# v projected for all tokens ahead of the tile loop, i and g per tile in three fp32r products

### What is the reference?

```python
h = rmsnorm(x, norm1) * (1 + sc1) + sh1
q, f_pre, i, g, v = split(h @ w_in)              # five panels of 512 columns
o_a, S = hgrn2_mix(q, f_pre, i, g, lb, hgrn_norm, S0)   # recurrence over tokens, gate silu(g)
o_b, new_hist = pool_mix(v, hist, start, w_pool, pool_scale)  # trailing means of v, windows 2/4/8/16
x = x + g1 * (concat(o_a, o_b) @ w_out)
h2 = rmsnorm(x, norm2) * (1 + sc2) + sh2
x = x + g2 * moe(h2)                             # top 4 of 32 experts
y = rmsnorm(x, final_norm)
```

### What was edited?

v is projected like f and q, as a third panel after them, over the chunks in the order 2, 3, 0, 1: the split h of chunks 0 and 1 is reloaded from DRAM. To that end h is stored in both its parts, and v goes to DRAM and is loaded per tile. The weights of i and g are split once into a buffer `ig`, and per tile i and g are formed by three fp32r products from the split h tile `hT2`. The last three eighths of g stand behind the router's transposes. The loads of later w_ada panels and of w_out are placed anew, and w_i and w_g are loaded again for the sample tokens, which keep fp32 products for i and g.

```diff
+        SWEEP = (2, 3, 0, 1)
+        UNITS = [(c, panel, m) for c in range(CHUNKS) for panel in range(2) for m in range(H)] + [(c, 2, m) for c in SWEEP for m in range(H)]
...
+            def load_v(t):
+                sp.wait_ge(s["carried"], t + 1)
...
+                sp.dma_start(vx[:, :, HIST:HIST + P], rows.rearrange("p (h n) -> p h n", h=H)).then_inc(s["v_in"], 16)
...
-            def project_v(t, src):
-                for m in range(H):
-                    for kt in range(KT):
-                        last = pe.matmul(X3[:, m * P:(m + 1) * P], w_v[:, kt, m * P:(m + 1) * P], src[:, kt * P:(kt + 1) * P],
-                                         start=(kt == 0), stop=(kt == KT - 1))
-                last.then_inc(s["v_mm"], 1)
-
-            def rows(bank, w, src, name):
-                for kt in range(KT):
-                    last = pe.matmul(bank[:, :], src[:, kt * P:(kt + 1) * P], w[:, kt, :], start=(kt == 0), stop=(kt == KT - 1))
-                last.then_inc(s[name], 1)
+            def rows(bank, j, kts):
+                for kt in kts:
+                    hh, hl = (hT2[:, kt, part, :] for part in range(2))
+                    wh, wl = (ig[:, j, part, kt, :] for part in range(2))
+                    pe.matmul(bank[:, :], hh, wh, start=(kt == 0), stop=False)
+                    pe.matmul(bank[:, :], hh, wl, start=False, stop=False)
+                    last = pe.matmul(bank[:, :], hl, wh, start=False, stop=(kt == KT - 1))
+                if kts[-1] == KT - 1:
+                    last.then_inc(s[("i_mm", "g_mm")[j]], 1)
...
                 mix(t, P, LV)
+                pe.wait_ge(s["gs"], t + 1)
                 pooling(t, P)
-                pe.wait_ge(s["gs"], t + 1)
-                pe.wait_ge(s["hT_in"], t * 16 + 16)
-                project_v(t + 1, hT)
+                pe.wait_ge(s["hT_in"], t * 16 + 32)
+                rows(X3, 0, range(KT))
                 transpose_o(t, P)
                 pe.wait_ge(s["pool_y"], t + 1)
-                rows(X2, w_i, hT, "i_mm")
+                rows(X2, 1, range(KT - 3))
...
                     route_rows(t - 1, P)
-                pe.wait_ge(s["vx"], t + 2)
-                rows(X3, w_g, hT, "g_mm")
+                rows(X2, 1, range(KT - 3, KT))
...
-            pe.wait_ge(s["w_v_in"], 48)
-            project_v(0, x)
+            for n in range(BLOCKS_FQ, len(UNITS)):
+                block_fqv(n)
+            pe.wait_ge(s["hT_in"], 16)
+            pe.wait_ge(s["ig_hi"], KT)
+            pe.wait_ge(s["ig_lo"], KT)
+            rows(X3, 0, range(KT))
             pe.wait_ge(s["modt"], BEFORE)
-            pe.wait_ge(s["w_i_in"], 32)
-            rows(X2, w_i, x, "i_mm")
-            pe.wait_ge(s["vx"], 1)
-            pe.wait_ge(s["w_g_in"], 16)
-            rows(X3, w_g, x, "g_mm")
+            rows(X2, 1, range(KT))
+            pe.wait_ge(s["u"], len(UNITS))
             tile(0, 0)
...
+            def keep_u(n):
+                c, panel, m = UNITS[n]
+                N = width(c)
+                dve.wait_ge(s["u_mm"], n + 1)
+                dve.wait_ge(s[f"u_out{n % USLOTS}"], stored(n % USLOTS, n))
+                dve.tensor_copy(ust[:, n % USLOTS, 0:N], u_ps[n % 4][:, 0:N]).then_inc(s["u"], 1)
```

More of the change, by code:

```diff
@@ L113, in mixing @@
         pdense, ident = keep["pdense"], keep["ident"]
-        ada_w, fq = keep["ada_w"], keep["fq"]
+        ada_w, fq, ig = keep["ada_w"], keep["fq"], keep["ig"]
         w_out, spare = keep["w_out"], keep["spare"]
@@ L119, in mixing @@
         w_rt = sb("w_rt", [P, KT, E])
+        with nc.sbuf_tensor("hT2", [P, KT, 2, P], F32R) as hT2:
+            pass
         mul1, add1, gate1, mul2, add2 = (sb(n, [P, D]) for n in ("mul1", "add1", "gate1", "mul2", "add2"))
@@ L185, in mixing @@
             ust = at_ahead("ust", [P, USLOTS, 2 * P + NS])
+        f, q, k, lf, b, eb, kend, dk = (sb(n, [P, HW]) for n in ("f", "q", "k", "lf", "b", "eb", "kend", "dk"))
         xr = sb("xr", [P, D])
         h2 = sb("h2", [P, D])
-        hT = sb("hT", [P, KT * P])
-        f, q, k, lf, b, eb, kend, dk = (sb(n, [P, HW]) for n in ("f", "q", "k", "lf", "b", "eb", "kend", "dk"))
+        mixT = sb("mixT", [P, KT * P])
+        v, gs = sb("v", [P, HW]), sb("gs", [P, HW])
+        S = sb("S", [P, HW])
+        lev = [sb(f"lev{i}", [P, HW]) for i in range(2)]
+        vx = sb("vx", [P, H, HIST + P])
+        pw1 = sb("pw1", [P, H * NB * (HIST + TS - 1)])
+        pw2 = sb("pw2", [P, (H - 1) * (HIST + P - 3)])
+        A = sb("A", [P, HW])
+        hTs = sb("hTs", [P, KT * NS])
+        rows_s = sb("rows_s", [P, HW])
         qb = q
[L192 to L195, removed]
         kT = dk
@@ L214, in mixing @@
         wada = [ada_w[:, j, :, :] for j in range(EARLY)] + [w[:, :, :] for w in (w_g, w_v, w_i, w_g)]
-        wada += [halves_spare[:, p % 2, :, :] for p in range(BEFORE, len(PANELS))]
+        halves_out = w_out[:, :, :].rearrange("p k n -> p (k n)").rearrange("p (j k n) -> p j k n", j=2, k=KT)
+        wada += [(halves_spare[:, 0, :, :], halves_out[:, 1, :, :])[p % 2] for p in range(BEFORE, len(PANELS))]
         bada = [gate1[0:NC, j * 512:(j + 1) * 512] for j in range(2)] + [w[:, :] for w in bada_e]
@@ L242, in mixing @@
                   "v": v, "gs": gs, "o": o, "kT": kT, "mixT": mixT, "pw": (pw1, pw2), "ss": ss, "rs": rs}
-        sample = {**quarters(1, 0, ("f", "q", "k", "lf")), **quarters(1, 1, ("b", "eb", "dk", "kend")),
-                  **quarters(1, 2, ("lev0", "lev1", "A", "wd")), **quarters(1, 7, ("row0",)),
+        sample = {**{n: rows_s[:, i * P:(i + 1) * P] for i, n in enumerate(("f", "q", "k", "lf"))}, **quarters(1, 1, ("b", "eb", "dk", "kend")),
+                  **quarters(1, 2, ("lev0", "lev1", "A", "wd")),
                   "v": strip(1, 3), "gs": strip(1, 4), "o": strip(1, 5), "kT": strip(1, 6), "mixT": w_v[:, 7, 0:KT * NS],
@@ L277, in mixing @@
         BLOCKS_FQ = 2 * H * CHUNKS
+        SWEEP = (2, 3, 0, 1)
+        UNITS = [(c, panel, m) for c in range(CHUNKS) for panel in range(2) for m in range(H)] + [(c, 2, m) for c in SWEEP for m in range(H)]
+        F_DONE, AGAIN = BLOCKS_FQ - H, BLOCKS_FQ + 3 * H
         u_ps = (L0, L1, X0, X1)
@@ L296, in stored @@
         def stored(j, before):
-            return sum(32 if p // (2 * H) == CHUNKS - 1 else 16 for p in range(j, before, USLOTS))
+            return sum(32 if UNITS[p][0] == CHUNKS - 1 else 16 for p in range(j, before, USLOTS))
         block = ctx.enter_context(nc.Block())
@@ L371, in _, with refill @@
             load_in(w_g, 3, "w_g_in")
[L372 to L375, removed]
+            for j in range(2):
+                sp.wait_ge(s[f"hT_out{j}"], 32 * CHUNKS // 2)
+            def refill(c, done):
+                sp.wait_ge(s["u_mm"], done)
+                for n in (2 * c, 2 * c + 1):
+                    part, at = part_of(n, P)
+                    sp.dma_start(part[:, :, :, at:at + P].bitcast(F32), scratch["hT"][n]).then_inc(s["h_back"], 16)
+            refill(0, BLOCKS_FQ + H)
+            sp.dma_start(hT2[:, :, :, :].bitcast(F32), scratch["hT"][0]).then_inc(s["hT_in"], 16)
+            sp.wait_ge(s["h_back"], 32)
+            refill(1, BLOCKS_FQ + 2 * H)
+            sp.wait_ge(s["u_mm"], AGAIN)
             for j in range(USLOTS):
-                sp.wait_ge(s[f"u_out{j}"], stored(j, BLOCKS_FQ))
-            sp.wait_ge(s["hT_out"], 16 * (TILES + 1))
+                sp.wait_ge(s[f"u_out{j}"], stored(j, AGAIN))
+            sp.wait_ge(s["hTs_out"], 16)
             sp.sem_inc(s["ready"], 1)
@@ L387, in load_hT @@
             def load_hT(t):
-                sp.dma_start(hT[:, :], scratch["hT"][t] if isinstance(t, int) else scratch["hT"][bass.ds(t, 1), :, :].rearrange("o p n -> (o p) n")).then_inc(s["hT_in"], 16)
+                sp.dma_start(hT2[:, :, :, :].bitcast(F32), scratch["hT"][t] if isinstance(t, int) else scratch["hT"][bass.ds(t, 1), :, :, :, :].rearrange("o p k u n -> (o p) k u n")).then_inc(s["hT_in"], 16)
+            def load_v(t):
+                sp.wait_ge(s["carried"], t + 1)
+                rows = scratch["fq"][2, t] if isinstance(t, int) else scratch["fq"][2, bass.ds(t, 1), :, :].rearrange("o p n -> (o p) n")
+                sp.dma_start(vx[:, :, HIST:HIST + P], rows.rearrange("p (h n) -> p h n", h=H)).then_inc(s["v_in"], 16)
             def residual(t):
@@ L413, in _ @@
             load_q(0)
-            for p in range(BEFORE, BEFORE + 2):
-                panel(p)
+            panel(BEFORE)
+            sp.wait_ge(s["u_mm"], len(UNITS))
+            for j in range(USLOTS):
+                sp.wait_ge(s[f"u_out{j}"], stored(j, len(UNITS)))
+            sp.sem_inc(s["ready"], 1)
+            panel(BEFORE + 1)
+            load_v(0)
+            w_out_view = a["w_out"][0].rearrange("(k p) n -> p k n", p=P)
+            sp.dma_start(w_out[:, 0:KT // 2, :], w_out_view[:, 0:KT // 2, :]).then_inc(s["w_out"], 16)
+            next_f(0)
+            sp.wait_ge(s["g_mm"], 1)
             load_hT(1)
-            next_f(0)
```

(160 more changed lines are left out.)

16 lines of the change are left out of this document (4 added, 12 removed).

### Where does the old version spend its time?

The page is one execution under the profiler, slowest core; times in us unless marked ns, Lnnn a source line. Parts: engine busy times, 40 slices in busy tenths (PEclk is TensorE's granted clock), DMA queues, the critical chain, the costliest instruction groups (busy, mean ns, idle before and its releaser), DMA issues.

```text
span 2171.2 us, 38517 instructions
## 1 busy us (share of the span) xinstructions
PE 2052.3 (95%) x11913; PEld 1505.2 (69%) x11947; DVE 1530.3 (70%) x2050; ACT 1283.7 (59%) x1717; POOL 767.4 (35%) x997
## 2 busy tenths in 40 slices
PE   6998999999958999999999999999999999999995
PEld 4896666666647676676676667877686677787552
DVE  4533456666868687677786669978796797898557
ACT  3532443334316576676675667867676686878544
POOL 3224345555722232222241313433233232334124
PEclk8999999999969999999999999999999999999997
DMA  9767511211368788798886779999899899999765
GB/s 349 238 219 270 171 49 49 68 53 52 91 220 318 257 322 291 281 347 317 280 325 234 286 263 379 389 332 356 287 375 335 294 345 336 354 375 390 247 217 182
DMA packets 154531, 572.26 MB, mean 264 GB/s; under 512 B 22560, under 2 KB 41773, under 8 KB 120165
## 3 DMA queue, kind: packets, MB, share of 16 engines
q1 hardware_dynamic: 127405, 511.87, 62.6%
q0 software_dynamic: 25520, 56.53, 10.4%
q10 hardware_dynamic: 1552, 3.13, 0.5%
HBM read 521.36 MB, written 50.29 MB: 263 GB/s over the span
## 4 chain that ended last, share of the span: by engine, by line
PE 63%; issue 3%; ACT 2%; DVE 1%; DVEq 0%; DMA 0%; ACTq 0%; POOLq 0%
PE pg L2237 11%; PE pg L2238 10%; PE pg L2240 10%; PE py L2196 6%; PE py L2172 6%; PE py L2176 5%; PE py L2173 5%; PE pg L2210 3%; PE pt L2167 1%; PE pg L2230 1%; ACT hi L2373 1%; PE pt L2161 1%; ACT aT L2385 1%; DVE lo L2465 0%; PE pt L2182 0%
## 5 line engine op out<-in xcount | busy, mean ns | idle before, releaser
L2237 PE MATMUL pg<-hi,xs 128*128 128x512 f32 x1056 | 429.4, 407 | 0.0
L2238 PE MATMUL pg<-lo,xs 128*128 128x512 f32 x1056 | 411.8, 390 | 0.0
L2465 DVE TENSOR_TENSOR lo<-spare,hi 128x1024 fp32r<-128x1024 f32 x264 | 306.3, 1221 | 81.7 <-ACT hi L2373 78.9
L2465 DVE TENSOR_TENSOR lo<-w_out,hi 128x1024 fp32r<-128x1024 f32 x272 | 313.8, 1221 | 69.4 <-ACT hi L2373 68.2
L2240 PE MATMUL pg<-hi,xs 128*128 128x512 f32 x1056 | 325.5, 389 | 0.0
L2465 DVE TENSOR_TENSOR lo<-raw,hi 128x1024 fp32r<-128x1024 f32 x264 | 314.2, 1221 | 7.0
L2373 ACT ACTIVATE hi<-w_out 128x1024 fp32r<-128x1024 f32 x272 | 265.5, 1049 | 33.5 <-SPq L2004 27.1
L2373 ACT ACTIVATE hi<-spare 128x1024 fp32r<-128x1024 f32 x264 | 259.2, 1048 | 43.3 <-PE pg L2240 43.3
L2373 ACT ACTIVATE hi<-raw 128x1024 fp32r<-128x1024 f32 x264 | 270.4, 1056 | 23.3 <-PE pg L2240 23.2
L2237 PEld LDWEIGHTS pg<-hi,xs 128*128 128x128 f32 x1056 | 198.3, 188 | 72.6 <-issue 14.1
L2172 PE MATMUL py<-hi,aT 128*128 128x512 f32 x528 | 219.5, 416 | 13.4 <-issue 7.8
(11 more groups left out here) (484 smaller groups left out, 3530.9 us busy)
## 6 DMA issues: line engine op xcount, KB each, us to landing
w_out<-in_w_gu SPq DMA_DIRECT2D x136, 1024.0 KB, 7.3
spare<-in_w_gu SPq DMA_DIRECT2D x132, 1024.0 KB, 10.6
raw<-in_w_down SPq DMA_DIRECT2D x132, 1024.0 KB, 8.3
ada_w<-in_w_ada SPq DMA_DIRECT2D x4, 2048.0 KB
spare<-in_w_ada SPq DMA_DIRECT2D x4, 2048.0 KB
moe_rows<-small SPq DMA_DIRECT2D x9, 512.0 KB, 6.4
w_v<-in_w_in SPq DMA_DIRECT2D x2, 2048.0 KB, 17.6
w_i<-in_w_in SPq DMA_DIRECT2D x2, 2048.0 KB, 18.9
```

What stands on the lines that cost most here:

```text
L2237: pe.matmul(pg[u][b][:, :], xs[:, kt, 0, :], wh[:, u, :], start=False, stop=False)
L2238: pe.matmul(pg[u][b][:, :], xs[:, kt, 0, :], wl[:, u, :], start=False, stop=False)
L2465: dve.tensor_tensor(lo[q % RING][:, :, :], grain(q % GRAINS), hi[q % RING][:, :, :].bitcast(F32), ALU.subtract).then_inc(s["lo"], 1)
```

### What were the times without the change?

| | before |
|---|---|
| time, median of 3 (lowest to highest) | 2170.12 us (2169.94 to 2174.38) |
| profiled execution: time, span | 2172.83 us, 2171.2 us |
| mean granted clock of TensorE | 0.974 |
| busy: TensorE, VectorE, ScalarE, GpSimd | 95%, 70%, 59%, 35% |
| TensorE busy, 400 to 450 us (loop tiles) | 49.66 of 50 us |
| VectorE, ScalarE, GpSimd busy, same stretch | 33.25, 19.15, 27.03 us |
| TensorE busy, 150 to 175 us (f and q) | 25.00 of 25 us |
| TensorE busy, 600 to 650 us (end of mixing) | 26.49 of 50 us, clock 0.63 |

### What did the forecast say?

TensorE looked like the tile loop's limit, but VectorE's chain to the router copy would cap the gain. 2170 + 36 (v's 46 less tile 0's 10.4) + 6 - 28 gave about 2184; predicted 2182 us, range 2150 to 2200.

### Faster or slower?

The kernel now needs 1.6% more time.

The changed kernel takes 2207.76 us (median of four, 2204.04 to 2210.58) against 2172.25 us (2169.94 to 2175.1) for the kernel before beside it: a ratio of 1.0163, 95% interval 1.0146 to 1.018. It is slower by about 35 us, more than forecast. The profiled execution took 2209.22 us, its span is 2207.5 us, 36.3 us over the span before, and TensorE's mean granted clock fell from 0.974 to 0.958.

The account below looks back on a forecast made before the run.

Parts of the forecast that it names:

- the stretch from the state products to VectorE's copy for the router does not shrink: Tile loop: VectorE works nearly without pause from 416.46 to 435.93, needing no v, i or g; TensorE waits twice.
- Sixteen units of v cost 46 us: Ahead of the loop: sixteen more units of 24 products, 2.8 us each, 3.2 for the four wider ones, 46 us.
- i and g take 5.45 us each: Per tile: 24 fp32r products at 0.227 us for each, 10.9 us together in place of 21.4.
- 28 us are saved: Tiles and sample part: 3 us in each of five loop tiles, 6 in tile 1, 5 in tile 0, 2 in sample part.
- start-up waits and the lower clock: Whole kernel: some 6 us added for start-up waits and for a lower clock after TensorE's new gaps.
- the clock: TensorE after its new gaps: a lower clock, counted only within some 6 us shared with start-up waits.
- GpSimd's levels: Loop tiles: only a small wait for GpSimd's next level, within the 3 us saved per tile.
- the first tiles: Tiles 0 and 1: 5 us saved in tile 0, held by GpSimd's windows and levels, and 6 in tile 1.
- The other side: All tiles: VectorE's chain packs tighter, TensorE stays the limit, 83 us go and 46 come, about 2133 us; faster had 0.22.

### Why was the prediction wrong in size and right in direction?

The main cause of the slowdown: v of all tokens now costs 47.0 us ahead of the tiles, and the tiles give almost nothing back for it. Only the work just ahead of tile 0, its v, i and g before and its i and g after, became 10 us shorter. Tiles 0 to 6 together take 349.2 us in place of 351.7, though TensorE has about 10.5 us less to do in each. In the loop, tiles 2 to 6, the time is set by VectorE's chain from the state products to the router, by GpSimd's chain just behind it, and by the lower clock after TensorE's new waits; tiles 0 and 1 lost time to waits for v and for rows of the modulation.

- **TensorE is continuous, but the stretch from the state products to VectorE's copy for the router does not shrink, and TensorE waits twice in it.** Right. The router starts 20.7 us after the state products in place of 24.4, just when that copy is done, and TensorE waits 0.7 and 1.8 us for the second norm's halves and 1.5 or 3.1 us for the copy. When GpSimd's slot lists were written one tile later, which delayed the copy by another 3.2 us, a loop tile grew from 48.9 to 52.1 us.
- **Sixteen units of v cost 46 us; i and g take 5.45 us each.** Right: 47.0 us, and 10.9 us for both.
- **28 us are saved, 15 in the loop, 6 in tile 1, 5 in tile 0 and 2 in the sample part, against 6 us for start-up waits and the lower clock: 22 us net.** This step failed. The loop gave 4.9 us, tile 1 lost 1.9, tile 0 lost 0.5, and the last tile with the sample tokens gave 0.2: 2.7 us net, 19 less than forecast. That is most of the distance from the forecast of 2182 us to the measured 2208. Three sizes were wrong: the clock, GpSimd's levels and the first tiles.
- *The clock.* It was one part of 6 us for the whole kernel. In the loop the granted clock fell from 1.00 to 0.92, with 0.50 for some microseconds behind each tile's wait, and the stretch from the router to the next state products grew from 25.5 to about 28.5 us. The router was counted with 1.9 us; its records took 3.6 us in the tile shown. With small identity products in TensorE's waits it took 1.9 us again and the stretch 26.8 us in a tile with clock 1.00, and the mean loop tile was 47.8 us: 1.1 us less per tile, 5.3 us in the loop. The prediction amounts to 46.9. The Trainium skill (TensorE: Matmul & The Clock Gate, What's actually happening) has two states of this clock, half rate when idle and full rate when busy; the trace agrees, with 0.50 after the wait and 1.00 a few microseconds later.
- *GpSimd's levels.* The prediction had a small wait for them. With the identity products in place TensorE waited 5.7 us for them in the loop, 1.2 to 2.0 us in each of four tiles, and with VectorE's copy ahead of its slot work as well (the fillers then only in the waits for the second norm) 3.6 to 4.0 us at a time.
- *The first tiles.* GpSimd's windows for tile 0 waited 8.8 us for v, whose load stood behind a 2 MB panel of w_ada, and TensorE then 10.6 us for a level; the prediction named GpSimd there and still counted 5 us saved. With the load ahead of the panel that wait was gone, and tile 0 took 49.9 us in place of 54.0. How much of this is owed to the load stays open, as with the load behind the panel other executions had 48.4 to 52.7 us. In tile 1 TensorE waited 5.3 us behind VectorE, which needed rows of the modulation that depend on later panels; no term of the sum stood for that.
- **The other side: VectorE's chain packs tighter, and the tiles give 83 us.** It did not. Even with VectorE's copy ahead of its slot work and fillers in TensorE's waits for the second norm the kernel took 2208.0 us: TensorE waited up to 4 us per tile for GpSimd instead. Only with GpSimd's slot lists moved out of the way as well did it take 2193.1 us, a loop tile 45.3 us. What would hold the tile at last was not tried.

Small slips of the working change nothing: the sum comes to 2184 and the forecast says 2182 us; 21.4 less 10.9 is 10.5 us and not 10.4; and in the loop tile read before the change the router's record ends at 441.65 us (439.78 + 1.87), not at about 441.2. The forecast of a slower kernel came true for the reason given, that v costs more ahead of the loop than the tiles return.

### What carries over to other kernels?

A nearly full TensorE says nothing about how far it can be relieved: before work is taken from it, measure in the old trace how long the other engines' chains run from one fixed point of the loop to the next, GpSimd's as well as VectorE's. Here they left room for about 2.4 of the 10.5 us (tiles of 47.5 us at full clock in place of 49.9). The work moved out of this loop cost its whole price where it landed, 47.0 us, and TensorE's new waits of a few microseconds were paid twice, once as idle time and once at the lower clock behind them.

### What had not been expected of the hardware

In each loop tile TensorE had waits of 0.7 and 1.8 us and, a few microseconds later, one of 1.5 or 3.1 us, and the granted clock fell behind them, to 0.50 from 428 to 432 us in one tile; its 16 router records took 3.59 us in place of 1.87. Filling these waits with unused products held the mean clock of the loop at 0.99 in place of 0.92 and shortened a tile from 48.9 to 47.8 us, although it added work.

A load of 256 KB issued 1 us behind one of 2 MB was not used until 9.1 us after its issue (226.09 to 235.16 us); put ahead of it, it was used 3.3 us after its issue (222.92 to 226.18 us).
